# A hybrid gated block on eight cores: a turned convolution buffer, weights kept in float32 or split by kind, and shorter paths to the norms

## The edit

- The product buffer holds the 31 products of a token next to each other, so the sum reads adjacent elements and the two writers write with a stride of 31 elements. It is one reduction for the last tile too. ScalarE takes 12 taps, GpSimd 19.
- The stream's order becomes `g`/`v`, `b`, `p`, `a` (with `w` ahead of the last), `o`, `x`, FFN, each 512 KB load by itself. Split are `p` from tile 3, `a`, `o`, `u` (but one) and 8 of 22 `d`: 72 groups in place of 101, all low halves by VectorE. The others are multiplied as float32.
- Squares (and the convolution's sums) are added over tiles, by VectorE or GpSimd, ahead of the mean matmuls.
- The first `g` and `v` tiles, and three `u` tiles, are products of the unnormed input; their results are scaled afterwards.
- The mix product runs output tile by output tile, its channels permuted; x1 goes by a product with an identity into the down accumulators. The down product has tokens on the partitions and 512 columns of weights as the moving operand, so the last norm is a sum along the free axis, and the output is token by token.

```diff
-WINDOWS = (2, 4, 8, 16)
+WINDOWS = (16, 8, 4, 2)
 NG = len(WINDOWS)
...
 GROUPS = [(kind, c) for c in range(KT) for kind in "gv"]
-GROUPS += [(kind, c) for kind in "pba" for c in range(KT)] + [("w", c) for c in range(NG // 2)]
-for _m in range(KT + MIX_LAG):
-    GROUPS += [("o", _m)] if _m < KT else []
-    GROUPS += [("x", _m - MIX_LAG)] if _m >= MIX_LAG else []
+GROUPS += [(kind, c) for kind in "bp" for c in range(KT)] + [("a", c) for c in range(KT - 1)]
+GROUPS += [("w", c) for c in range(NG // 2)] + [("a", KT - 1)]
+GROUPS += [(kind, c) for kind in "ox" for c in range(KT)]
 for _p in range(FT + DOWN_LAG):
     GROUPS += [("u", 2 * _p), ("u", 2 * _p + 1)] if _p < FT else []
     GROUPS += [("d", _p - DOWN_LAG)] if _p >= DOWN_LAG else []
...
-EARLY_SPLIT = (4, 5, 6, 7, 8)
-LATE_SPLIT = (26, 27, 28, 29, 30, 31)
-SPLIT = [n for n, (kind, c) in enumerate(GROUPS) if kind in "aoxud" or n in EARLY_SPLIT or n in LATE_SPLIT]
+NATIVE = [AT["b", c] for c in range(KT)] + [AT["p", c] for c in range(3)] + [AT["x", c] for c in range(KT)] + [AT["u", 5]] + [AT["d", c] for c in range(FT) if c % 2 == 0 or c in (7, 13, FT - 1)]
+SPLIT = [n for n, (kind, c) in enumerate(GROUPS) if kind in "bpaoxud" and n not in NATIVE]
 NTH_SPLIT = {n: i for i, n in enumerate(SPLIT)}
...
-CHUNKS = NGROUPS // 2
-RAW = 9
...
+SPLIT_DOWNS = [c for c in range(FT) if AT["d", c] in NTH_SPLIT]
...
+RAW = 18
+RING = 13
+HI_AHEAD, LO_AHEAD = 7, 5
...
-POOL_ALSO = (29, 31, 33)
-BY_POOL = [n for n in SPLIT if n in POOL_ALSO or n >= MIX_FROM and NTH_SPLIT[n] % 3 == 1]
-ACT_TAPS = 11
+WARM = 13
+STAT_LAG = 2
+UNNORMED = 3
+ACT_TAPS = 12
 POOL_TAPS = TAPS - ACT_TAPS
...
-ADD_LAG = 4
+ADD_LAG = 2
...
-MEAN_BEFORE = AT["b", 1]
-VAR_BEFORE = MEAN_BEFORE + 3
-DIFF_AT = AT["v", KT - 1] + ADD_LAG + 2
-INV_AT = DIFF_AT + 5
-Z_SPLIT_AT = INV_AT + 5
-SWISH_AT = VAR_BEFORE
...
+MEAN_BEFORE = AT["p", 0]
+DIFF_AT = AT["p", 1]
+SQUARE_AT = AT["p", 1]
+VAR_BEFORE = AT["p", 4]
+STD_AT = AT["p", 4]
+INV_AT = AT["p", 4]
+SWISH_AT = [AT["p", c] for c in (5, 6, 7)]
+Z_AT = [AT["a", c] for c in (0, 1, 2, 3)]
+YB_AT = (AT["w", 1], AT["a", KT - 1])
+SQ_SUMMED = 6
...
-        conv = [tiles(shared[:, i * CONV_COLS:(i + 1) * CONV_COLS], N) for i in range(CONV_BUFS)]
...
+        conv = [tiles(shared[:, i * CONV_COLS:(i + 1) * CONV_COLS], TAPS) for i in range(CONV_BUFS)]
...
+            for k in range(k0, k1):
+                act.activation(xu[:, k, :], xs[:, k, :], ACT.Copy, scale=par1("norm_mix", k)).then_inc(x_gained_a, 1)
...
                         act.wait_ge(added, m - CONV_BUFS + 1)
-                    act.activation(conv[m % CONV_BUFS][:, k, :], glu[:, m, k:k + N], ACT.Identity,
+                    act.activation(conv[m % CONV_BUFS][:, :, k], glu[:, m, k:k + N], ACT.Identity,
...
+            vec.tensor_tensor(sq[:, 0:4, :], sq[:, 0:4, :], sq[:, 4:8, :], ALU.add).then_inc(sq_v, 1)
+            vec.wait_ge(sq_v, 2)
+            vec.tensor_tensor(sq[:, 0:2, :], sq[:, 0:2, :], sq[:, 2:4, :], ALU.add).then_inc(sq_v, 1)
...
-                vec.tensor_tensor(xg[:, k0:k1, :], xg[:, k0:k1, :], over_tiles(rstd[:, 0:T], k1 - k0), ALU.mult).then_inc(normed, 1)
...
-            def add_up(c, first, taps, waits, to, done):
-                for made, value in waits:
-                    vec.wait_ge(made, value)
-                products = conv[c % CONV_BUFS][:, first:first + taps, :].rearrange("p k n -> p n k")
-                vec.tensor_reduce(to, products, mybir.AxisListType.X, ALU.add).then_inc(done, 1)
...
+            vec.wait_ge(group_done, 1)
+            vec.tensor_tensor(sig[:, 0, :], place(("g", 0), T), rstd[:, 0:T], ALU.mult).then_inc(g0_scaled, 1)
+            vec.wait_ge(group_done, 2)
+            vec.tensor_tensor(glu[:, 0, :], place(("v", 0), T), rstd[:, 0:T], ALU.mult).then_inc(v0_scaled, 1)
...
+                    if n == AT["v", m] + ADD_LAG:
+                        vec.wait_ge(conv_a, (m + 1) * ACT_TAPS)
+                        vec.wait_ge(conv_p, m + 1)
+                        vec.tensor_reduce(acc[:, m, :], conv[m % CONV_BUFS], mybir.AxisListType.X, ALU.add).then_inc(added, 1)
...
+                if kind == "x":
+                    vec.wait_ge(group_done, n + 1)
+                    vec.tensor_tensor(x1[:, c, :], place((kind, c), N), xs[:, c, T - N:T], ALU.add).then_inc(x1_done, 1)
+                    vec.wait_ge(x1_done, c + 1)
+                    vec.tensor_scalar(hg[:, c, :], x1[:, c, :], par1("norm_ffn", c), None, ALU.mult).then_inc(x1_gained, 1)
+                    for k in range(max(0, c - 1), c + (c == KT - 1)):
+                        vec.wait_ge(hu_hi_done, k + 1)
+                        vec.tensor_tensor(hu_lo[:, k, :], hg[:, k, :], hu_hi[:, k, :], ALU.subtract).then_inc(hu_lo_done, 1)
...
+            def scale(c):
+                vec.wait_ge(group_done, AT["u", c] + 1)
+                vec.tensor_tensor(scaled[:, c, :], place(("u", c), N), rstd[:, 0:N], ALU.mult).then_inc(un_scaled, 1)
+            scale(0)
...
-                vec.tensor_tensor(res[:, k0:k1, :], res[:, k0:k1, :], over_tiles(rstd[:, 0:OWN], k1 - k0), ALU.mult).then_inc(res_done, 1)
+            vec.tensor_scalar(half(res, 0), half(res, 0), rstd[:, 0:1], None, ALU.mult).then_inc(res_v, 1)
...
-                    pool.tensor_tensor(conv[c % CONV_BUFS][:, ACT_TAPS:TAPS, :], windows(glu[:, c, ACT_TAPS:ACT_TAPS + N], POOL_TAPS),
+                    pool.tensor_tensor(conv[c % CONV_BUFS][:, :, ACT_TAPS:TAPS].rearrange("p n k -> p k n"),
+                                       windows(glu[:, c, ACT_TAPS:ACT_TAPS + N], POOL_TAPS),
                                        w.unsqueeze(2).broadcast_to([P, POOL_TAPS, N]), ALU.mult).then_inc(conv_p, 1)
+                if n == AT["v", KT - 1]:
+                    pool.wait_ge(added, 4)
+                    after(pool.tensor_tensor(acc_sum, acc[:, 0:2, :], acc[:, 2:4, :], ALU.add))
+                    pool.wait_ge(added, 6)
+                    pool.tensor_tensor(acc_sum, acc_sum, acc[:, 4:6, :], ALU.add).then_inc(acc_summed, 1)
+                if n == SUMS_AT[0]:
+                    pool.wait_ge(ln_sqd, len(HALVES))
+                    after(pool.tensor_tensor(ln_sq[:, 0:4, :], ln_sq[:, 0:4, :], ln_sq[:, 4:8, :], ALU.add))
+                    pool.tensor_tensor(ln_sq[:, 0:2, :], ln_sq[:, 0:2, :], ln_sq[:, 2:4, :], ALU.add).then_inc(sq_summed, 1)
+                    pool.wait_ge(ln_mean, 1)
...
+            def down(n, c, x):
+                for h in range(DOWN_BANKS):
+                    if n in NTH_SPLIT:
+                        x_hi, x_lo = x
+                        hi, lo = half(half_of(w_hi, n), h), half(half_of(w_lo, n), h)
+                        nc.tensor.matmul(down_acc(h), x_lo, hi, start=False, stop=False, skip_group_check=True)
+                        nc.tensor.matmul(down_acc(h), x_hi, hi, start=False, stop=False, skip_group_check=True)
+                        mm = nc.tensor.matmul(down_acc(h), x_hi, lo, start=False, stop=c == FT - 1, skip_group_check=True)
+                    else:
+                        mm = nc.tensor.matmul(down_acc(h), x[0], half(raw_of(n), h), start=False, stop=c == FT - 1,
+                                              skip_group_check=True)
+                    if c == FT - 1 and h == 0:
+                        mm.then_inc(down_bank_done, 1)
+                mm.then_inc(group_done, 1)
...
-            mean(bank(STAT_BANK, 0, T), sq, {k: (sq_a if k < KT // 2 else sq_v, 1) for k in range(KT)}, n1_mean)
+            mean(bank(STAT_BANK, 0, T), [(sq[:, k, :], (sq_v, 3)) for k in range(2)], n1_mean)
...
                 if n == MEAN_BEFORE:
-                    mean(bank(STAT_BANK, 0, N), acc, {c: (added, c + 1) for c in range(KT)}, ln_mean)
+                    mean(bank(STAT_BANK, 0, N), [(acc_sum[:, k, :], (acc_summed, 1)) for k in range(2)] +
+                         [(acc[:, k, :], (added, k + 1)) for k in (6, 7)], ln_mean)
                 elif n == VAR_BEFORE:
...
+            def x1_tile(k):
+                pe.wait_ge(x1_done, k + 1)
+                nc.tensor.matmul(bank(DOWN_BANK + k // DOWN_PER_BANK, k % DOWN_PER_BANK * P, P), x1[:, k, TAIL:N], ident,
+                                 start=k % DOWN_PER_BANK == 0, stop=False, skip_group_check=True)
...
                 if kind == "o":
-                    output_tile(n, (kind, c), (z_hi, z_lo), 0, (lambda k: (z_lo_done, k + 1)) if c == 0 else None)
+                    output_tile(n, (kind, c), (z_hi, z_lo), 0, quarter_ready(z_lo_done) if c == 0 else None)
                     continue
-                if c == 0:
-                    pe.wait_ge(sga_done, KT)
-                    pe.wait_ge(yb_done, KT)
-                pe.wait_ge(mg_lo_done, c + 1)
-                for m in range(KT):
-                    mm = product(mix_acc(m), n, m, (mg_hi[:, c, :], mg_lo[:, c, :]), c == 0 and m % MIX_PER_BANK == 0,
-                                 c == KT - 1, True)
-                    if c == KT - 1 and m % MIX_PER_BANK == MIX_PER_BANK - 1:
```

(166 more changed lines are left out.)

293 lines of the change are left out of this document (151 added, 142 removed).

## What the kernel has to compute

```python
h = rmsnorm(x, norm_mix)
proj = h @ w_in + b_in          # 5 parts of 1024 columns: v, g, p, a, b
u = v * sigmoid(g)
u = causal_dwconv(u, 31 taps)   # per channel
ya = silu(layernorm(u)) @ conv_w_out
pooled = trailing means of p over 2, 4, 8, 16 tokens (4 channel groups) - p
yb = (pooled @ pool_w by group) * pool_scale
x = x + (sigmoid(a) * ya + sigmoid(b) * yb) @ mix_w_out
h = rmsnorm(x, norm_ffn)
u = causal_dwconv(h @ ffn_w_up, 3 taps)      # 2 * 2816 columns
x = x + (gelu(u_a) * u_g) @ ffn_w_down
out = rmsnorm(x, norm_final)
```

## The kernel as it stood

| what | before |
|---|---|
| device time, median of 3 runs | 292.08 us (291.49 to 292.39) |
| span of the profiled execution, slowest core (its own device time is not told apart on the page) | 289.1 us |
| spans of the eight cores | 288.0 to 289.1 us |
| PE busy | 222.6 us (77%) |
| DVE busy | 258.2 us (89%) |
| ACT busy | 181.7 us (63%) |
| POOL busy | 180.2 us (62%) |
| HBM read | 65.97 MB, mean 230 GB/s over the span, some 335 in the busy slices |
| convolution sums, DVE | 58.9 us in 9 instructions |
| low halves, DVE and POOL | 127.3 us (70) and 71.4 us (31) |

### Its profile

One profiled execution on the slowest core, in us unless ns is written; L12 is line 12 of the kernel. 1 busy time (PEld: TensorE's weight loads), 2 busy tenths in 40 slices (PEclk: granted clock), 3 DMA queues, 4 the chain that ended last, 5 costly groups with the idle time before them and its releaser, 6 DMA issues.

```text
span 289.1 us, 7113 instructions; the slowest of 8 cores (288.0 to 289.1 us)
## 1 busy us (share of the span) xinstructions
PE 222.6 (77%) x2910; PEld 211.8 (73%) x2910; DVE 258.2 (89%) x279; ACT 181.7 (63%) x358; POOL 180.2 (62%) x115
## 2 busy tenths in 40 slices
PE   7696799575665499986995589998888888888751
PEld 7595799465655499985894579997877778778741
DVE  1849999999999999999999877999999999999834
ACT  3425444444699089981659369778688687786450
POOL 0005555555678970541888505889989899899930
PEclk9999799989879599999999799999999999999997
DMA  6999999973504059999999974869999999600002
GB/s 177 306 334 341 334 333 334 332 260 144 144 5 147 0 170 284 323 351 318 328 335 329 358 269 148 246 214 289 275 309 306 305 309 305 216 2 2 0 3 73
DMA packets 10592, 66.95 MB, mean 232 GB/s; under 512 B 1088, under 2 KB 2112, under 8 KB 2752
## 3 DMA queue, kind: packets, MB, share of 16 engines
q1 hardware_dynamic: 10560, 66.50, 70.6%
HBM read 65.97 MB, written 0.52 MB: 230 GB/s over the span
## 4 chain that ended last, share of the span: by engine, by line
DVE 39%; PE 25%; issue 16%; ACT 8%; DMA 5%; POOL 3%; SPq 1%; ACTq 0%; DVEq 0%; POOLq 0%
DVE w_lo L278 15%; DVE acc L476 11%; PE ps L684 7%; PE ps L686 6%; PE ps L685 6%; DMA raw<-in_stream 5%; DVE shared L568 4%; ACT shared L415 3%; PE ps L675 3%; POOL w_lo L278 2%; ACT w_hi L310 2%; DVE xg L517 2%; PE ps L681 2%; DVE shared L533 1%; POOL shared L660 1%
## 5 line engine op out<-in xcount | busy, mean ns | idle before, releaser
L278 DVE TENSOR_TENSOR w_lo<-raw,w_hi 128x1024 bf16<-128x1024 f32 x70 | 127.3, 1830 | 0.6 <-ACT w_hi L310 0.4
L684 PE MATMUL ps<-h_lo,w_hi 128*128 128x130 bf16 (+1 forms) x504 | 90.3, 222 | 18.7 <-DVE shared L568 12.8
L310 ACT ACTIVATE w_hi<-raw 128x1024 bf16<-128x1024 f32 x96 | 100.1, 1051 | 0.0
L685 PE MATMUL ps<-h_hi,w_hi 128*128 128x130 bf16 (+1 forms) x504 | 90.3, 222 | 1.3 <-issue 1.3
L686 PE MATMUL ps<-h_hi,w_lo 128*128 128x130 bf16 (+1 forms) x504 | 90.2, 222 | 0.0
L278 POOL TENSOR_TENSOR w_lo<-raw,w_hi 128x1024 bf16<-128x1024 f32 x31 | 71.4, 2303 | 13.6 <-ACT w_hi L310 13.6
L684 PEld LDWEIGHTS ps<-h_lo,w_hi 128*128 128x128 bf16 x504 | 49.3, 98 | 24.8 <-issue 18.2
L638 POOL TENSOR_TENSOR shared<-glu,par 128x2600 f32<-128x2600 f32 x8 | 36.7, 4591 | 47.1 <-DVE glu L484 27.0
L681 PE MATMUL ps<-xg,raw 128*128 128x160 f32 (+2 forms) x336 | 52.1, 320 | 17.1 <-DVE glu L484 6.8
L681 PEld LDWEIGHTS ps<-xg,raw 128*128 128x128 f32 x336 | 50.0, 213 | 19.0 <-issue 19.0
L476 DVE TENSOR_REDUCE acc<-shared 128x130 f32<-128x4030 f32 (+1 forms) x8 | 58.9, 7378 | 0.1
(11 more groups left out here) (87 smaller groups left out, 325.2 us busy)
## 6 DMA issues: line engine op xcount, KB each, us to landing
raw<-in_stream SPq DMA_DIRECT2D x61, 1024.0 KB, 11.4
raw<-in_stream SPq DMA_DIRECT2D x2, 512.0 KB, 8.0
xs<-in_x SPq DMA_DIRECT2D x2, 320.0 KB, 4.3
out<-sga SPq DMA_DIRECT2D x2, 256.0 KB, 2.6
par<-in_par SPq DMA_DIRECT2D x1, 292.5 KB, 6.2
```

The costliest lines, as they stand in the source:

```text
L278: eng.tensor_tensor(half_of(w_lo, n), raw_of(n), half_of(w_hi, n), ALU.subtract).then_inc(done, 1)
L310: act.activation(half_of(w_hi, n), raw_of(n), ACT.Copy).then_inc(hi_done, 1)
L684: nc.tensor.matmul(dst, hi, x_lo, start=start, stop=False, skip_group_check=shared)
L685: nc.tensor.matmul(dst, hi, x_hi, start=False, stop=False, skip_group_check=shared)
```

## Expected

VectorE was taken to set the pace in the convolution (sums read with a stride) and in the FFN. Savings: 292 - 18 - 9 - 15 - 12 - 3 = 235 us, taken as 234, range 217 to 254.

## Measured

Faster: a run takes 20.0% less time than it did.

The changed kernel takes 233.53 us (median of 5 runs) against 291.75 us: a ratio of 0.8002, 95% interval 0.7986 to 0.8018. The forecast was 234 us in 217 to 254. In some executions the cores of one die have a lower granted clock and take some per cent longer, whatever the kernel (one of these five, 247.02 us); ratios leave them out.

What follows compares the result with a forecast made beforehand.

Steps and rivals of the forecast that it cites:

- up to the last sum: Convolution and its start: 18 us saved by faster sums, 9 us by dropped early splits and unnormalised first products.
- last sum to the first up product: Chain to the FFN: fewer mean matmuls, mix tile by tile and unnormalised first up tiles save 15 us net.
- FFN: FFN: a pair takes 4.7 us in place of 5.28, by VectorE and three loads; 22 x 0.58 = 12 us saved.
- last norm and store: End of the kernel: the token-major end saves 3 us.
- the faster sums: Convolution: adjacent reading cuts a sum from 7.70 to an estimated 4.5 us; 8 x 2.2 = 18 us saved.
- the next limit: Convolution: ScalarE then limits, with 12 taps of 0.40 us and its sigmoid, about 5.7 us.
- the early splits and the unnormed first products: Start: the five early splits go and the first products no longer wait for the norm; 9 us saved.
- The way to slower: Sum no faster, strided writes at double price, low halves binding the FFN at 6 us: about 305 us; slower 0.05.

## Review

### Why the prediction was right, and where two of its terms missed

The prediction added up savings by stage, from 292 down to 235 us, and said 234; the kernel took 233.53. The total is right to 0.5 us in part by luck: two stages missed by 10 us each, in opposite directions. By the spans (289.1 to 231.3 us, 57.8 less):

| stage | forecast | measured |
|---|---|---|
| up to the last sum | 18 + 9 = 27 us | 98.0 - 60.8 = 37.2 us |
| last sum to the first up product | 15 us | 70.7 - 65.7 = 5.0 us |
| FFN | 12 us | 111.1 - 99.6 = 11.5 us |
| last norm and store | 3 us | 9.3 - 5.2 = 4.1 us |

**The main cause.** The sum over the 31 taps read its products 520 bytes apart. With the buffer turned the same 4030 elements take 4.35 us in place of 7.70, 1.08 ns each in place of 1.91. This alone, put into the kernel before, gave 270.76 us against 291.8; taken back out of the changed kernel it made the median span of four cores, at a granted clock of 0.95, 253.7 us in place of 229.3. It is the largest part that was measured alone, 21 to 24 of the 58 us. The forecast had the cause right and the time of a sum nearly (4.5 us), and gave the faster sums 18 us. The Trainium skill, "SBUF — State Buffer", section "Specifications (TRN2)", has it that accesses want at least two hits in a 16-byte line for full bandwidth; the trace agrees, at 1.91 against 1.08 ns.

**What the prediction missed there: who limits next, and at what pace.** It took ScalarE, at 12 taps of 0.40 us, for the next limit, with a period of 5.7 us. The 0.40 us was the mean duration of one tap, and taps overlap: 11 of them span 3.44 us before, 0.31 us from one to the next. GpSimd sets the pace, with a multiplication of 4.7 us, and the sums follow at 4.8 us; VectorE, with 4.35 us for the sum and 0.37 for its product with the gate, stands close behind. From the end of the first to the end of the last sum 33.8 us pass in place of 57.4, and the first sum itself is 3.4 us shorter: 27.0 us for the eight sums where 18 were forecast.

The start came nearly as forecast: the first sum begins at 22.6 us in place of 33.0, 10.3 us sooner (on the slowest core; it is 19.3 to 22.6 us over the eight), where 9 us were given to the early splits and the unnormed first products together. With the buffer turned in the kernel before, dropping the five early splits as well took 10.7 us off (270.76 to 260.09), with the first sum begun at 26.05 us in place of 33.32. The splits had put VectorE, which all sums need, to work that TensorE could spare it by multiplying float32.

**The stretch from the last sum to the FFN was over-sized.** The forecast was 15 us; 5.0 us came. TensorE's busy time in it did not fall: 57.8 us before, from 98 to 168.7 us, and 59.25 us after, from 61 to 126.5 us. The prediction counted the waits that go: before, 7.5 us pass from the last sums of x1, at 161.2 us, to the first up product, and now 1.2 us. It counted too little of the work that comes: the eight `p` tiles now stand in this stretch where seven `b` tiles stood, with some 13.6 us of products in place of 11.4, and the mix in float32 takes 1.79 us per group where 24 products at 57 ns are 1.37 us, 3.4 us over eight. Up to the first taps of the FFN, which need the norm, the stretch is hardly shorter at all: 73.0 us after the last sum in place of 73.6. What the first up product gained is that three up tiles no longer wait for the norm.

A new wait came as well. TensorE stands 4.5 us, from 91.9 to 96.4 us, ahead of the first `o` tile. The low half of that group was done at 89.6 us. What the kernel makes TensorE wait for is the bank of PSUM (the memory that TensorE writes to) that takes the tile: it holds the last pooling result until VectorE has scaled it into `yb`, and in VectorE's order this scaling stands behind six low halves. VectorE and TensorE after (start us, us, engine, line):

```profile
87.28 5.76 DVE L488 TENSOR_TENSOR w_lo<-raw,w_hi 128x1024 bf16<-128x1024 f32 x5
92.96 1.12 DVE L552 SCALAR_TENSOR_TENSOR sg<-ps,par,sg 128x130 f32<-128x130 f32 x4
94.00 1.21 DVE L488 TENSOR_TENSOR w_lo<-raw,w_hi 128x1024 bf16<-128x1024 f32 x1
95.14 1.12 DVE L552 SCALAR_TENSOR_TENSOR sg<-ps,par,sg 128x130 f32<-128x130 f32 x4
96.36 0.27 PE L742 MATMUL ps<-xg,w_hi 128*128 128x130 bf16 x1 [4.51 <-issue]
```

On each of the eight cores TensorE goes on 0.10 us after the last of these scalings ends (here at 96.26 us). The profile names no releaser for this wait, and no run moved the scaling. After it the granted clock is 0.50 for 4.9 us, the lower of the two levels of TensorE's clock (1.2 GHz): the products come every 0.11 us in place of 0.057, which costs another 2.4 us.

**The FFN.** The forecast was a pair (two up groups and one down group) of 4.7 us in place of 5.28, from VectorE and from the stream. Measured are 4.5 us in place of 5.24 (the forecast had added durations that overlap a little), and TensorE sets the new one: it is busy 92.4 of the 94 us from 132 to 226 us. Over 22 pairs this would be 16 us; 11.5 came by the table, as the first up products now begin 7.3 us ahead of the first taps, before 2.9 us. The stream looked like a limit, by its DMA share of 1.00 at 328 GB/s from 150 to 200 us; with half of the bytes the kernel took 234.9 us, no less. The choice of groups does what the forecast said, it takes low halves from VectorE: with all down groups split, and four slots in place of two for the halves of the products, VectorE has no gap, the pair takes 4.95 us and the kernel 245.3 us, though TensorE is then less busy (83.2 of the same 94 us). (The forecast counted 2.36 low halves in a pair; there are 51 in 22 pairs, 2.32.) With GpSimd's low halves gone, VectorE's are short: 1.28 us in the mean, before 1.83 us.

**The way to slower did not come.** It asked for a strided write at double price. A GpSimd tile of 19 taps took 4.34 us written adjacently (in the changed kernel with the buffer turned back) and about 4.7 us with the stride; six taps of ScalarE 1.86 and 1.99 us. The writers pay 7 to 9%, the reader gained 44%.

The parts that were not run alone (unnormed first products, means over summed tiles, the order of the mix, tokens on the partitions at the end) share what the turned buffer and the dropped splits leave, some 26.5 of the 58.2 us, together with the choice of groups, and their split is read from the traces only.

### What to carry to other kernels

When a reduction sets the pace, look at the stride of its read first: put the summed axis innermost and let the writers take the stride, which here cost them under a tenth. Price the next limit by the step from one instruction to the next in the timeline, not by the mean duration of one, and count for each stage the work that moves into it beside the waits that leave it. When an engine stands with its operands ready, ask what frees the place that it writes to. Where a high busy share of the stream meets a full TensorE, cut the bytes to see which one holds; and give a short ring of converted tiles enough slots before judging a split by its time.

### What the runs showed of the hardware

- VectorE reads float32 with a stride of 520 bytes at 1.91 ns an element in a reduction, adjacent ones at 1.08 ns.
- The reduction is not slowed by GpSimd beside it: 4.34 to 4.35 us each time, with the multiplication beside it or without, while a low half (a subtraction of two SBUF operands) beside such a multiplication lasted 5.45 us in the kernel before, and 1.22 us in the median. The Trainium skill, "SBUF — State Buffer", section "Who interferes with whom", says that on trn2 a reduction never contends for the port pair that VectorE and GpSimd share, and a two-input operation from SBUF does; the trace agrees on both.
- A strided write is dear to neither writer: GpSimd's multiplication took 8% longer with a step of 124 bytes (4.70 against 4.34 us), ScalarE's taps 7% (1.99 against 1.86 us for six).
- A ring of two slots between three in-order engines cost 1.6 us in each of nine pairs (6.52 against 4.95 us), with no engine busy more than 76% of the time.
